# Eight sample rows spread over four partition quadrants in a hybrid conv-retention-MoE step

**Profile.** How to read it: one execution, slowest core, us unless ns; L and a number is a source line. 1 busy time by engine, 2 the same in 40 slices (tenths; PEclk the granted TensorE clock), 3 DMA queues, 4 the chain that set the end, 5 groups by cost and what they waited for, 6 DMA issues and landing times.

```text
span 1550.2 us, 17423 instructions
## 1 busy us (share of the span) xinstructions
PE 1429.2 (92%) x5803; PEld 631.6 (41%) x5803; DVE 839.9 (54%) x2117; ACT 215.1 (14%) x366; POOL 494.8 (32%) x426
## 2 busy tenths in 40 slices
PE   5899999999999999989999999999989999999947
PEld 2344454555445554534433334433323333333313
DVE  1038677999989898886333333333333333333327
ACT  1111222313121223232000000000000000000003
POOL 0000110111112131234445445454544545454410
PEclk9999999999999999997899999999999999999978
DMA  9978212112121010332899999999999999999976
GB/s 332 322 295 314 83 40 98 44 68 85 38 75 41 5 43 29 111 116 65 288 370 372 358 368 378 376 345 333 376 360 355 386 366 353 333 317 343 368 202 262
DMA packets 93580, 364.69 MB, mean 235 GB/s; under 512 B 19109, under 2 KB 30793, under 8 KB 68351
## 3 DMA queue, kind: packets, MB, share of 16 engines
q1 hardware_dynamic: 69527, 304.30, 50.7%
q0 software_dynamic: 23968, 59.35, 15.4%
HBM read 323.11 MB, written 62.13 MB: 249 GB/s over the span
## 4 chain that ended last, share of the span: by engine, by line
DMA 40%; PE 25%; DVE 20%; issue 8%; SPq 4%; ACT 2%; POOL 1%; POOLq 0%; DVEq 0%; ACTq 0%
DMA acc_rows<-W,kT 17%; DMA acc_rows<-xr,kT 14%; PE U L659 9%; DVE cv L1267 7%; PE R L712 6%; DMA acc_rows<-xr,shared_f 4%; PE U L871 3%; DMA W<-h_rows,q_r 2%; SPq L406 2%; DMA W<-in_w_ada 2%; PE R L887 1%; PE R L623 1%; PE U L842 1%; SPq L413 1%; POOL W L1755 1%
## 5 line engine op out<-in xcount | busy, mean ns | idle before, releaser
L659 PE MATMUL U<-W,hT 128*128 128x512 f32 x864 | 384.2, 598 | 1.2 <-issue 1.2
L1267 DVE SCALAR_TENSOR_TENSOR cv<-win,cw,cv 128x128 f32<-128x128 f32 x960 | 254.9, 343 | 1.4
L887 PE MATMUL R<-W,glu 128*32 128x512 f32 (+2 forms) x1024 | 241.0, 597 | 1.3 <-DVE glu L1565 1.3
L871 PE MATMUL U<-W,hT 128*128 128x512 f32 (+2 forms) x784 | 236.7, 607 | 5.2 <-issue 5.2
L659 PEld LDWEIGHTS U<-W,hT 128*128 128x128 f32 x864 | 162.1, 192 | 187.5 <-issue 187.5
L871 PE MATMUL U<-W,cat 128*32 128x512 f32 (+2 forms) x1264 | 235.8, 596 | 0.0
L1552 DVE STREAM_TRANSPOSE cat<-W 128x1024 f32<-128x1024 f32 x33 | 67.6, 2049 | 203.0 <-DMA W<-h_rows,q_r 203.0
L1552 DVE STREAM_TRANSPOSE hT<-x_t 128x1024 f32<-128x1024 f32 x33 | 67.2, 2038 | 194.1 <-DMA x_t<-h_rows,q_r 152.1
L887 PEld LDWEIGHTS R<-W,glu 128*32 128x32 f32 (+2 forms) x1024 | 83.8, 138 | 151.0 <-issue 149.4
L1755 POOL DMA_INDIRECT W<-h_rows,q_r x128 | 129.2, 1010 | 50.0 <-issue 50.0
L871 PEld LDWEIGHTS U<-W,hT 128*128 128x128 f32 (+2 forms) x784 | 91.0, 158 | 127.0 <-issue 125.8
(11 more groups left out here) (296 smaller groups left out, 1158.0 us busy)
## 6 DMA issues: line engine op xcount, KB each, us to landing
W<-in_w SPq DMA_DIRECT2D x192, 1024.0 KB, 15.4
W<-in_w_ada SPq DMA_DIRECT2D x24, 1024.0 KB, 8.8
W<-in_w_in SPq DMA_DIRECT2D x6, 2048.0 KB, 19.9
W<-acc_rows SPq DMA_DIRECT2D x16, 512.0 KB, 10.4
h_rows<-xr SPq DMA_DIRECT2D x9, 512.0 KB, 2.7
x_t<-in_x_prompt SPq DMA_DIRECT2D x8, 512.0 KB
W<-in_w_out SPq DMA_DIRECT2D x1, 4096.0 KB, 17.5
xr<-in_x_prompt SPq DMA_DIRECT2D x8, 512.0 KB
```

What stands on the lines that cost most here:

```text
L659: last = mm(U[BANK[g]][:, :], hT[:, k, :], w_in[:, k, 512 * g:512 * g + 512], start=k == 0, stop=k == KT - 1)
L871: last = mm(U[1][cols, :], xgT[z][:, k, cols], w13[:, :, k, :], start=k == 0, stop=k == KT - 1)
L887: last = mm(R[cols, 512 * half:512 * half + 512], hidT[:, f, cols], weights[:, at:at + 512], start=f == 0, stop=f == FT - 1)
L1267: ins = v.scalar_tensor_tensor(cv[:, c, :], win[:, c, w:w + P], cw[:, c, w:w + 1], cv[:, c, :], ALU.mult, ALU.add)
```

**Old kernel.**

| | before |
|---|---|
| time, median of 3 runs | 1552.83 us (1551.73 to 1553.51) |
| span of the profiled execution | 1550.2 us |
| PE busy in the span | 1429.2 us (92%) |
| DVE busy | 839.9 us (54%) |
| ACT, POOL busy | 215.1 us, 494.8 us |
| bytes moved | 364.69 MB, mean 235 GB/s |
| chain that ended last | DMA 40%, PE 25%, DVE 20%, issue 8% |
| DVE, L1267: the convolution taps, x960 | 254.9 us |

**Reference program.**

```python
mod = silu(c) @ w_ada + b_ada            # shift, scale, gate, twice
h = rmsnorm(x) * (1 + sc_m) + sh_m
a, b, q, k, v, g = split(h @ w_in)       # 1024 -> 6 x 512
glu = a * sigmoid(b)
conv_out = silu(layernorm(depthwise_conv_31(concat[state_conv, glu])))
o, s_new = retention(rotary(q) * 128**-0.5, rotary(k), v, state_ret)   # 4 heads of 128
ret_out = groupnorm(o) * silu(g)
x = x + gt_m * (concat[conv_out, ret_out] @ w_out)
h = rmsnorm(x) * (1 + sc_f) + sh_f
x = x + gt_f * (shared_expert(h) + sum of the top 6 of 64 routed SwiGLU experts)
y = rmsnorm(x)                           # also returned: the new conv and retention states
```

**Change tried.** The eight sample rows are no longer a tile of 128 rows but four copies of a 32-row strip: partition 32*j + b holds piece j (a head, a quarter of the channels, a quarter of the model width) of sample row b. The projection with w_in and the product with w_out become four 32-column matmuls side by side, each on its own quarter of the output. The new retention state no longer adds the old state through an identity matmul on PE with a scaled copy on ACT: PE multiplies k and v on a row strip, and DVE does `state * gamma + product`. Elementwise work of the sample is on 128 partitions x 128 or 256 columns. The sample work is interleaved with the rest of prompt tile 7, and the sample rows are placed by the router before prompt tile 7, which comes last. The state products move behind the first shared-expert matmuls, the masked v is made on POOL, and the states' load comes earlier. Three experts are loaded before the new states are stored, where it was two.

Only the core of the diff is shown; left out are the buffers' places, the stores of the sample rows, the index arguments of `groups_kept`, `experts_kept` and `place`, the rest of ACT and the constants.

```diff
@@ -481,13 +495,24 @@
             load_rope(TP - 1)
             sp.dma_start(out["new_conv_sample"][0][:, 0:CW - 2, :],
                          t["state_conv"][0][:, 1:CW - 1, :]).then_inc(newconv_out, 16)
+            def pieces(rows):
+                return [(slice(32 * j, 32 * j + NS), rows[:, QW * j:QW * j + QW]) for j in range(4)]
+            sp.wait_ge(s_pe, S_U1)
+            for b in range(NS):
+                sp.dma_start(S0[:, b], t["state_ret"][0][b].rearrange("h d e -> d h e")).then_inc(s0_in, 16)
+            sp.dma_start(mid[:, 0:992], t["state_conv_t"]).then_inc(sconv_in, 16)
+            sp.dma_start(own_row, t["own_row"]).then_inc(sconv_in, 16)
+            sp.dma_start(gret_s, t["ret_norm_rows"]).then_inc(sconv_in, 16)
+            sp.dma_start(same_b, t["same_b"]).then_inc(smod2_in, 16)
+            sp.dma_start(xs, t["x_sample_rows"]).then_inc(smod2_in, 16)
+            for o, m in ((gates_s, 2), (As, 4), (Bs, 3)):
+                for rows, piece in pieces(mod_rows[1:9, D * m:D * m + D]):
+                    sp.dma_start(o[rows, :], piece).then_inc(smod2_in, 16)
             store_route(TP - 2)
             load_residual(TP - 1)
...
@@ -548,12 +571,13 @@
             load_in_line(0)
             sp.wait_ge(slots_out, 16 * TOPK * NT)
             load_in_line(1)
+            sp.wait_ge(vmask_ready, 1)
+            load_in_line(2)
             sp.wait_ge(state_upd, 2 * H)
             for b in range(NS):
-                sp.dma_start(out["new_ret_sample"][0, b].rearrange("h d e -> d h e"),
-                             S0[:, b // 2, b % 2, :, :]).then_inc(newret_out, 16)
+                sp.dma_start(out["new_ret_sample"][0, b].rearrange("h d e -> d h e"), S0[:, b]).then_inc(newret_out, 16)
             sp.wait_ge(newret_out, 16 * (NS + 1))
-            for s in range(2, NE):
...
@@ -677,12 +701,31 @@
                 last.then_inc(done, 1)
             def state_product(n):
-                h, half = n // 2, n % 2
+                half, h = n // H, n % H
+                rows = slice(32 * h, 32 * h + NS)
                 pe.wait_ge(state_upd, floor(n - 1))
-                at = slice(512 * (n % 2), 512 * (n % 2) + 512)
-                mm(R[:, at], k_s[:, P * h:P * h + P], vmask[:, 2 * half:2 * half + 2, :, P * h:P * h + P], start=True, stop=False)
-                mm(R[:, at], ident[:, :], S0[:, 2 * half:2 * half + 2, :, h, :], start=False, stop=True).then_inc(state_mm, 1)
+                mm((X[:, 512:1024], R2)[n % 2][:, :], k_s[rows, :], vmask[rows, 4 * half:4 * half + 4, :],
+                   start=True, stop=True).then_inc(state_mm, 1)
+            def sample_project():
+                pe.wait_ge(hT_ready, NT)
+                pe.wait_ge(sg_ready, TP)
+                pe.wait_ge(k_rot, TP)
+                for bank, (first, past) in enumerate(((0, 4), (4, 6))):
+                    for k in range(KT):
+                        for j in range(4):
+                            last = mm(U[bank][32 * j:32 * j + 32, 0:HD * (past - first)], hT[:, k, 0:32],
+                                      w_heads[:, k, first:past, j, :], start=k == 0, stop=k == KT - 1)
+                    last.then_inc(s_pe, 1)
+            def rows_trans(at, src):
+                return tr(U[at // 512][:, at % 512:at % 512 + P], src, ident[:, :])
+            def few_sum(at, src, done):
...
@@ -793,69 +836,83 @@
             body(4)
             with pe.Fori(5, TP) as i:
                 body(i)
-            body(TP, nxt=False)
...
+            four(q_r, q_posed, win_ready, TP, q_rot, TP)
+            sample_project()
+            positions(TP - 4, pick, TP - 1)
+            mix_out(TP - 2)
+            four(k_r, k_posed, qT_ready, TP, k_rot, TP)
+            pe.wait_ge(kT_ready, TP)
+            for h in range(H):
+                last = mm(T4[:, h, :], kT[:, h, :], qT[:, h, :], start=True, stop=True)
+            last.then_inc(scores_done, 1)
+            pe.wait_ge(s_dve, S_GLU)
+            pe.wait_ge(s_dve, S_ROT)
+            rows_trans(0, glu_s)
+            rows_trans(896, q_s).then_inc(s_pe, 1)
+            pe.wait_ge(sm_ready, TP)
+            pe.wait_ge(v_ready, TP)
+            pe.wait_ge(dest_ready, TP - 3)
+            pe.wait_ge(S_ready, TP - 1)
+            pe.wait_ge(y_gated, TP - 1)
+            pe.wait_ge(x2_ready, TP - 1)
+            pe.wait_ge(h2_ready, TP - 1)
+            for h in range(H):
+                mm(inner[:, h, :], sm[:, h, :], v_t[:, P * h:P * h + P], start=True, stop=True)
+                mm(cross[:, h, :], qT[:, h, :], S[:, h, :], start=True, stop=True)
+            pe.wait_ge(kd_ready, TP)
+            for h in range(H):
+                last = mm(R24[:, h, :], k_d[:, P * h:P * h + P], v_t[:, P * h:P * h + P], start=True, stop=True)
+            last.then_inc(ret_done, 1)
+            pe.wait_ge(s_act, S_QT)
+            pe.wait_ge(s_act, S_VG)
+            pe.wait_ge(s_dve, S_TAPS)
             pe.wait_ge(s0_in, 16 * NS)
-            pe.wait_ge(sg_ready, NT)
-            pe.wait_ge(k_rot, NT)
             for half in range(2):
                 for h in range(H):
-                    last = mm(U[half][32 * h:32 * h + NS, :], qT[:, h, 0:NS], S0[:, 2 * half:2 * half + 2, :, h, :], start=True, stop=True)
...
+                    last = mm(U[half][32 * h:32 * h + 32, :], qT_s[:, 32 * h:32 * h + 32], S0[:, 4 * half:4 * half + 4, h, :],
+                              start=True, stop=True)
+            last.then_inc(s_pe, 1)
+            rows2_trans(TP - 2, hT_ready, NT)
+            pe.wait_ge(s_dve, S_CONV)
+            pe.wait_ge(s_dve, S_CROSSED)
+            few_sum(0, cv_s, s_pe)
+            router(TP - 2, TP)
+            pe.wait_ge(s_act, S_SQ)
+            few_sum(NS, sq_s, s_pe)
+            pe.wait_ge(s_dve, S_RET)
+            rows_trans(512, o_s).then_inc(s_pe, 1)
+            four(o_t[:, :, :].rearrange("p h e -> p (h e)"), ret_posed, score_ready, TP - 1, ret_ready, TP, R24)
+            pe.wait_ge(catB_ready, TP)
+            for n in range(2):
+                mix_part(n, range(CT, KT), True, False)
+            pe.wait_ge(s_act, S_CATA)
+            pe.wait_ge(s_act, S_CATB)
+            for k in range(KT):
+                for j in range(4):
+                    last = mm(Us[32 * j:32 * j + 32, :], cat_s[:, k, :], w_out[:, k, QW * j:QW * j + QW], start=k == 0, stop=k == KT - 1)
+            last.then_inc(s_pe, 1)
+            norm_sum(cv, sum1_done, conv_ready, TP)
+            positions(TP - 3, pick, TP)
+            pe.wait_ge(s_act, S_SSQ)
+            mm(Us[:, 0:1], same_b, ssq_s, start=True, stop=True).then_inc(s_pe, 1)
+            pe.wait_ge(cen_ready, TP)
+            norm_sum(sq, sum2_done, sq_ready, TP)
+            pe.wait_ge(s_dve, S_H2)
+            for i in range(2):
+                last = rows_trans(256 + P * i, h2_s[:, P * i:P * i + P])
+            last.then_inc(s_pe, 1)
+            pe.wait_ge(catA_part, 4 * TP)
+            mix_part(0, range(CT), False, True)
+            mix_part(1, range(CT), False, True).then_inc(wout_done, 1)
+            pe.wait_ge(s_act, S_H2T)
+            for k in range(KT):
+                last = mm(logits_s, h2T_s[:, k, 0:NS], w_rt[:, k, :], start=k == 0, stop=k == KT - 1)
+            last.then_inc(s_pe, 1)
+            positions(TP - 2, pick, TP)
             rows2_trans(TP - 1, hT_ready, NT)
-            pe.wait_ge(dest_ready, TP - 1)
+            positions(TP - 1, pick_s[:, :], TP)
+            pe.wait_ge(dest_ready, TP)
             router(TP - 1, TP)
-            pe.wait_ge(vmask_ready, 1)
-            for n in range(3):
-                state_product(n)
...
@@ -911,25 +968,16 @@
             shw_all = [(0, 4, shw)]
-            positions(TP - 1, pick, NT)
...
             pe.wait_ge(shw_in, 48)
-            pe.wait_ge(x2_ready, NT)
             up(0, shw_all, 0)
-            positions(TP, pick_s[:, :], NT)
-            for n in range(3, 5):
-                state_product(n)
+            pe.wait_ge(score_ready, TP)
+            positions(TP, pick, TP)
             rank_products()
-            state_product(5)
             hidden_trans(0)
-            for n in range(6, 2 * H):
+            pe.wait_ge(vmask_ready, 1)
+            pe.wait_ge(dest_ready, NT)
+            pe.wait_ge(h2T_ready, TP)
+            for n in range(2):
                 state_product(n)
             def parts_of(x):
@@ -956,7 +1004,9 @@
                 up(x, parts_of(x), x % 2)
                 if x == 1:
                     spread_lists()
-                    pe.wait_ge(state_upd, 2 * H)
+                if x < 4:
+                    for n in range(2 * x, 2 * x + 2):
+                        state_product(n)
                 down(x - 1, parts_of(x - 1))
                 hidden_trans(x)
                 if x == 3:
...
-            def state_update(n):
-                h, half = n // 2, n % 2
-                act.wait_ge(state_mm, n + 1)
```

(270 more changed lines are left out.)

249 lines of the change are left out of this document (89 added, 160 removed).

**Outcome.** The kernel needs nearly the same time, 0.35% more.

The change made the kernel slower: 1556.37 us against 1551.2 us before, medians of 20 runs each, ratio 1.0035 (95% interval 1.0027 to 1.0043). 1535 us was forecast. The loss is small, but clear of the noise: the interval lies above 1.

The account below looks back on a forecast made before the run. PE was taken to set the pace up to about 660 us, then a serial tail up to the experts. Gains of 20 and 5 us less 7 for a slower clock made 18 us, giving 1535 us, range 1519 to 1551.

Parts of the forecast that it names:

- what PE is spared: Sample projection about 42 to 10.5 us, w_out 14 to 3.5, state products one matmul each: about 65 us less on PE.
- how little of that reaches the path: Most of PE's saving is off the remaining path, where DVE's last prompt-tile taps, about 33 us, routings and norms remain.
- the lead at the entry of the expert stage: Last placement about 20 us earlier, 5 us more from state products ahead of the second block, less 7: 18 us.
- a slower clock: In the tail, PE with less work and more waits is granted a lower clock, costing about 7 us.
- shifts unchanged: The expert stage, bound by PE and serial scatters alike, moves earlier as a whole, keeping the 18 us gain.
- The danger: PE at half clock throughout the tail, and experts 3 onwards waiting for the states, eat the gain: 1556 us; slower 0.07.

**Why the prediction was wrong.**

**The main cause.** The change is slower because expert weights come late at the sixth expert block. The new retention states of the samples were computed before the second expert block in the old kernel; in the changed one their products are spread over the first four. The store of these states waits for the last update (35.1 us of waiting on the DMA queue), and the load of expert 3 waits for the store, as it goes into the same buffer and stands behind it in the queue's order. That load went out at 789.71 us instead of 769.00 and had landed at 802.4, and PE, idle for 12.56 us, began the block at 802.51. With the products moved back ahead of the second block and all else of the change kept, the idle time was gone and the kernel took 1540.47 us, 0.67% under the kernel before (interval 0.51% to 0.84%). With only the loads of the old kernel held back, it took 1569.09 us, 1.2% over.

**Right in the parts, too high in the sum: what PE is spared.** Four 32-column matmuls side by side were forecast to bring the sample's projection from 42 to 10.5 us and its w_out from 14 to 3.5; the trace shows 10.53 and 3.66. The Trainium skill, page "TensorEngine Tiling (Array Packing)", section "Theoretical Speedup", gives up to 4 times for a dimension of 32 or less; the trace agrees: 128 instructions in 10.53 us, where 96 full-width ones of the six groups took about 42. With the state products, 65 us less on PE was forecast in all. PE's busy time fell by 54.9 us between 585 and 830 us (230.04 to 175.14) and by 47.9 us in the whole span. Some of the matmuls that stayed took longer: 32 routing matmuls of two prompt tiles 7.3 us, where they had taken 4.0.

**Right: how little of that reaches the path, and the lead at the entry of the expert stage.** The forecast was 20 us on the last placement, 5 more at the second block, less 7 for a slower clock: 18. Measured: 13.1 us at the order of the experts and 18.9 us at the second block. No run separates the 20 from the 7; only their difference is borne out. The clock did fall: 0.72 granted on average from 657 to 718 us, 0.84 before. The two halves of prompt tile 7's w_out, 16 instructions each, took 8.85 and 9.78 us, where they had taken 7.13 and 9.69: 1.8 us more in all. PE had waited 6.77 and 3.28 us shortly ahead of them.

**Wrong: that the expert stage "shifts unchanged".** This is the step that failed. The lead at the second block was taken as the gain of the whole kernel. Three things stood in between. The lists of the experts' rows came only at 744.9 us, so 7.04 us went in a wait behind the second block, and of 18.9 us of lead 10.9 were left there. The state products that moved behind the first blocks lay on PE's path: the lead was 9.3 us at the first block's down-projection and 7.7 us when the fourth block began. The late load then turned 8.0 us of lead at the fifth block into 4.3 us of delay at the sixth. From there on the stage did shift unchanged: to its last matmuls it took 689.58 us, and 689.43 before.

**The danger was named, but not priced by itself.** The forecast mentioned, in its sentence on the slower outcome, that expert 3 and those behind it wait for the states. It joined this to a PE at half clock throughout and gave both together 1556 us and a chance of 0.07. That 1556.37 us was measured is luck as to the number: half clock throughout was not seen (w_out of prompt tile 7 took 18.63 us against 16.82, the first shared block's first matmuls 9.07 against 9.20). Nor does the clock explain the loss: over the whole run it was 0.954 in the changed kernel and 0.952 in the faster one with the products early. The waiting could have been worked out, as an estimate, from the profile of before and the diff alone. The last pair of products is placed behind the fourth block's first matmuls, which end at 781.2 us before and would end near 763 us with the forecast's 18 us of lead. The store and its landing took 16.7 us before (750.14 to 766.87), which puts the load of expert 3 near 780 us, 11 us later than before, while the block that needs it would come 18 us earlier, near 780 as well. Nothing is left for the load's own time, 15.4 us in the median of the page before. So the wait was due even by the forecast's own lead.

**How much the change can give.** With the products early the sixth block came 8.9 us ahead of the kernel before, and the time fell by 10.1 us; without any products 13.7 us and 13.4 us. The forecast of 1535 us was thus near the kernel that has no state work at all (1537.2 us). What keeps these two from the full 18.9 us is read from the traces only: without products, PE waits 7.82 us for the lists; with early products, it has no wait there, as the products fill the time from 728.38 us until the second block begins at 739.53. No run made the lists come earlier.

**What to carry to other kernels.**

A lead at the start of a stage that is busy throughout counts only if everything the stage consumes moves with it: for each buffer that a later load needs, follow who must let go of it, and where that owner's work now stands in its engine's order. Work that is taken off one engine's path and put "somewhere behind" may be the thing that another queue is waiting for, here 1 us matmuls that gated 3 MB loads. To see whether a stage hands on a shift, compare the distance between two marks inside it over several kernels.

**What the runs showed that was not expected.**

The same eight stores of 256 KB took 5.99 us to issue with the queue empty (changed kernel), 12.00 us behind one expert's load (before) and 17.61 us behind two (products early). The two other kernels fit in: 17.86 us behind two (no products) and 6.74 us with the queue empty (the kernel before, its loads held back). So starting the store 32.86 us earlier (743.05 against 775.91) advanced the load behind it by only 23.97 us (765.74 against 789.71). The Trainium skill, page "DMA: Bandwidth & Descriptors", section "Queues, rings and completion order", says that descriptors are consumed in ring order on each engine. The traces agree in so far as the first store landed at 758.4 us with the products early, behind the load ahead of it (757.6); that issuing itself takes longer behind loads is what these five times show.
